# Expert weights queued two pairs at a time, rows moved in pairs of sub-blocks, first four sub-blocks picked by TensorE

### What does this kernel compute?

```python
N_EXPERTS, TOP_K, D_EXPERT = 16, 2, 512
def hybrid_layer(x, ...):
    ...                                   # recurrence and attention -> mix
    x = layer_norm(DN_ALPHA * x + mix @ w_out, ln1_g, ln1_b)
    f = moe_ffn(x.reshape(bsz * seq, d), router_w, router_bias, w_exp_gate, w_exp_up, w_exp_down)
    return layer_norm(DN_ALPHA * x + f.reshape(bsz, seq, d), ln2_g, ln2_b)

def moe_ffn(...):
    expert_idx, gates = route(x2, router_w, router_bias)     # 2 experts of one group per token
    ...                                   # rows sorted by expert into padded blocks
    hb = silu(xb @ w_exp_gate[e]) * (xb @ w_exp_up[e])
    yb = hb @ w_exp_down[e]
    ...                                   # rows gathered back, weighted by the gates, summed per token
```

### What was edited?

It does four things. SyncE waits, before it issues a weight pair, until the pair two before it has landed, so at most two are in the queues (from the fourth expert on; the first three experts are loaded as before). ScalarE issues stores and fetches only in every second sub-block, two of each at once, stores ahead of fetches; a pair waits until the previous pair of its kind has landed. `xg` and `yb` have eight buffers each instead of four. TensorE picks the rows of sub-blocks 0 to 3 (before: 0 and 1), and SyncE fetches sub-blocks 4 to 7 after the scatter. The rest of the diff is the counting that goes with it, and places in SBUF.

```diff
@@ -151,14 +151,14 @@
-        xg = at(179, "xg", [P, 4, WIDE])
...
-        yb = at(187, "yb", [P, 4, WIDE])
-        choose = at(191, "choose", [P, 2, TT, SUB])
...
+        xg = at(179, "xg", [P, 8, WIDE])
+        yb = at(187, "yb", [P, 8, WIDE])
...
+        choose = at(199, "choose", [P, TT, P])
...
@@ -342,12 +342,22 @@
                     load(2, GATE_UP)
                     load(2, (4, 5))
                     sp.wait_ge(scat, 16 * 2 * TT * (ly + 1))
-                    sp.dma_start(xg[:, 2:3, :], lanes(xbuf[2:3])).then_inc(S["first_in"], 16)
+                    sp.wait_ge(*due("xgd", 3))
+                    for k in range(4, 8):
+                        sp.dma_start(xg[:, k:k + 1, :], lanes(xbuf[k:k + 1])).then_inc(S["first_in"], 16)
+                        if k % 2:
+                            sp.wait_ge(*due("first_in", 16 * (k - 3)))
+                            sp.sem_inc(xg_in, 32)
+                    before = [(DEEP - 1, 4), (DEEP - 1, 5)]
                     for e in range(DEEP, N_EXP):
-                        sp.wait_ge(*due("gu_free", e - DEEP + 1))
-                        load(e, GATE_UP)
-                        sp.wait_ge(*due("dn_free", e - DEEP + 1))
-                        load(e, (4, 5))
+                        for t in GATE_UP + (4, 5):
+                            if t == GATE_UP[0]:
+                                sp.wait_ge(*due("gu_free", e - DEEP + 1))
+                            if t == 4:
+                                sp.wait_ge(*due("dn_free", e - DEEP + 1))
+                            sp.wait_ge(*landed(ly, *before.pop(0)))
+                            load(e, (t,))
+                            before.append((e, t))
                     if ly < DEPTH - 1:
                         sp.wait_ge(*due("gu_free", N_EXP - 1))
                         for n in range(RA):
...
@@ -594,11 +604,11 @@
                     m.then_inc(S["cntd"], 1)
 
 
-                    def pick_rows(which):
+                    def pick_rows(which, b):
 
                         for i in range(TT):
                             for j in range(LANES):
-                                m = nc.tensor.matmul(bank[3][j * SUB:(j + 1) * SUB, 0:WIDE], choose[:, which, i, :], x[:, i, j * WIDE:(j + 1) * WIDE], start=(i == 0), stop=(i == TT - 1))
+                                m = nc.tensor.matmul(bank[b][j * SUB:(j + 1) * SUB, 0:WIDE], choose[:, i, which * SUB:(which + 1) * SUB], x[:, i, j * WIDE:(j + 1) * WIDE], start=(i == 0), stop=(i == TT - 1))
                         m.then_inc(S["xrd"], 1)
 
                     def turn_x(rows):
...
@@ -655,7 +665,8 @@
                             if e == 0:
                                 with pe.If(b < 1):
                                     pe.wait_ge(*due("chosen1", 1))
-                                    pick_rows(1)
+                                    for which, b_ in ((1, 3), (2, 1), (3, 6)):
+                                        pick_rows(which, b_)
                                     pe.wait_ge(*due("xgd", 2))
                                     turn_x(xg[:, 1, :])
                                 with pe.If(b > 0):
...
@@ -887,27 +897,33 @@
                     def fetch():
 
                         act.wait_ge(xg_in, x_goal)
-                        act.dma_start(xg[:, bass.ds(act.snap(xslot, min_val=0, max_val=3), 1), :], lanes(xbuf[bass.ds(act.snap(xrow, min_val=0, max_val=MAX_SUBS + 2), 1)])).then_inc(xg_in, 16)
-                        act.reg_add(x_goal, x_goal, 16)
-                        act.reg_add(xrow, xrow, 1)
-                        act.reg_add(xslot, xslot, 1)
-                        act.reg_mod(xslot, xslot, 4)
+                        for _ in range(2):
+                            act.dma_start(xg[:, bass.ds(act.snap(xslot, min_val=0, max_val=7), 1), :], lanes(xbuf[bass.ds(act.snap(xrow, min_val=0, max_val=MAX_SUBS + 6), 1)])).then_inc(xg_in, 16)
+                            act.reg_add(xrow, xrow, 1)
+                            act.reg_add(xslot, xslot, 1)
+                        act.reg_add(x_goal, x_goal, 32)
+                        act.reg_mod(xslot, xslot, 8)
 
                     def store():
 
+                        act.wait_ge(scat, 16 * 2 * TT * (ly + 1))
                         act.wait_ge(S["yevd"], gy)
                         act.wait_ge(yst, y_goal)
-                        act.dma_start(lanes(xbuf[bass.ds(act.snap(yrow, min_val=0, max_val=MAX_SUBS - 1), 1)]), yb[:, bass.ds(act.snap(yslot, min_val=0, max_val=3), 1), :]).then_inc(yst, 16)
-                        act.reg_add(y_goal, y_goal, 16)
-                        act.reg_add(gy, gy, 1)
-                        act.reg_add(yrow, yrow, 1)
-                        act.reg_add(yslot, yslot, 1)
-                        act.reg_mod(yslot, yslot, 4)
-
-                    act.reg_mov(xrow, 3)
-                    act.reg_mov(xslot, 3)
+                        for _ in range(2):
+                            act.dma_start(lanes(xbuf[bass.ds(act.snap(yrow, min_val=0, max_val=MAX_SUBS), 1)]), yb[:, bass.ds(act.snap(yslot, min_val=0, max_val=7), 1), :]).then_inc(yst, 16)
+                            act.reg_add(yrow, yrow, 1)
+                            act.reg_add(yslot, yslot, 1)
+                        act.reg_add(y_goal, y_goal, 32)
+                        act.reg_add(gy, gy, 2)
+                        act.reg_mod(yslot, yslot, 8)
+
+                    act.reg_mov(xrow, 8)
+                    act.reg_mov(xslot, 0)
                     act.reg_mov(yrow, 0)
                     act.reg_mov(yslot, 0)
+                    act.reg_mov(odd, 0)
+                    act.reg_add(gy, g, 2)
+                    act.reg_add(x_goal, x_goal, 96)
                     act.wait_ge(*due("xrd", 1))
                     nc.scalar.activation(xg[:, 0, :], bank[3][:, 0:WIDE], ACT.Copy).then_inc(S["xgd"], 1)
                     act.reg_add(gt, g, ly)
...
@@ -919,15 +935,18 @@
                         with act.Fori(0, blocks) as b:
                             act.wait_ge(S["gud"], g)
                             nc.scalar.activation(sg[0:2 * SUB, :], bank[0][2 * SUB:P, 0:WIDE], ACT.Silu).then_inc(S["sgs"], 1)
-                            if e == 0:
-                                act.wait_ge(scat, 16 * 2 * TT * (ly + 1))
-                            fetch()
-                            if e == 0:
-                                with act.If(b > 0):
+                            with act.If(act.snap(odd, min_val=0, max_val=1) < 1):
+                                if e == 0:
+                                    with act.If(b > 0):
+                                        store()
+                                        fetch()
+                                else:
                                     store()
-                            else:
-                                store()
+                                    fetch()
                             act.reg_add(g, g, 1)
+                            act.reg_add(odd, odd, 1)
+                            act.reg_mod(odd, odd, 2)
+                    act.reg_add(gy, g, 0)
                     store()
                     act.wait_ge(xg_in, x_goal)
                     act.wait_ge(yst, y_goal)
...
@@ -1285,15 +1305,19 @@
                     link(tt(gate[:, TT:2 * TT], w2, wr, ALU.mult))
                     def take_y():
 
+                        dve.reg_alu(y_goal, y_k, 1, ALU.logical_shift_right)
+                        dve.reg_mul(y_goal, y_goal, 32)
+                        dve.reg_add(y_goal, y_goal, y_base)
                         dve.wait_ge(S["yd"], gy)
                         dve.wait_ge(yst, y_goal)
-                        nc.vector.tensor_copy(yb[:, bass.ds(dve.snap(yslot, min_val=0, max_val=3), 1), :].rearrange("p o n -> p (o n)"), bank[5][:, 0:WIDE]).then_inc(S["yevd"], 1)
+                        nc.vector.tensor_copy(yb[:, bass.ds(dve.snap(yslot, min_val=0, max_val=7), 1), :].rearrange("p o n -> p (o n)"), bank[5][:, 0:WIDE]).then_inc(S["yevd"], 1)
                         dve.reg_add(gy, gy, 1)
-                        dve.reg_add(y_goal, y_goal, 16)
+                        dve.reg_add(y_k, y_k, 1)
                         dve.reg_add(yslot, yslot, 1)
-                        dve.reg_mod(yslot, yslot, 4)
+                        dve.reg_mod(yslot, yslot, 8)
 
                     dve.reg_mov(yslot, 0)
+                    dve.reg_mov(y_k, 0)
                     dve.wait_ge(*due("nbd", 1))
                     for e in range(N_EXP):
                         blocks = dve.value_load(nblk[0:1, e:e + 1], min_val=1, max_val=SEQ // SUB)
...
@@ -1305,6 +1329,10 @@
                                 with dve.If(b < 1):
                                     dve.wait_ge(*due("xrd", 2))
                                     nc.vector.tensor_copy(xg[:, 1, :], bank[3][:, 0:WIDE]).then_inc(S["xgd"], 1)
+                                    dve.wait_ge(*due("xrd", 4))
```

(66 more changed lines are left out.)

### What did one profiled run look like?

One profiled execution on the slowest core, in us unless ns is written; L12 is line 12 of the kernel. 1 busy time (PEld: TensorE's weight loads), 2 busy tenths in 40 slices (PEclk: granted clock), 3 DMA queues, 4 the chain that ended last, 5 costly groups with the idle time before them and its releaser, 6 DMA issues.

```text
span 1431.7 us, 27133 instructions
## 1 busy us (share of the span) xinstructions
PE 1105.8 (77%) x10612; PEld 714.1 (50%) x10612; DVE 518.0 (36%) x1007; ACT 300.3 (21%) x503; POOL 139.6 (10%) x154
## 2 busy tenths in 40 slices
PE   7999989975677688678189999899576786786770
PEld 6786667732343244334068866677333343443340
DVE  5375675710111111112753756657011111111026
ACT  4236453310000000000322375533000000000001
POOL 1200000110000000000622001001100000000007
PEclk9999999986898889879579999999878798898795
DMA  9422025857865757753412220257677576676614
GB/s 372 166 74 74 30 89 235 326 204 306 340 259 227 303 208 292 285 210 130 180 59 88 74 74 30 89 235 323 278 291 290 212 300 276 224 297 265 234 42 176
DMA packets 68553, 292.21 MB, mean 204 GB/s; under 512 B 6264, under 2 KB 27256, under 8 KB 43384
## 3 DMA queue, kind: packets, MB, share of 16 engines
q1 hardware_dynamic: 42744, 253.33, 45.5%
q10 hardware_dynamic: 21120, 20.97, 4.5%
q0 software_dynamic: 4608, 16.78, 3.1%
HBM read 263.27 MB, written 27.79 MB: 203 GB/s over the span
## 4 chain that ended last, share of the span: by engine, by line
DMA 40%; PE 37%; issue 10%; DVE 8%; ACT 2%; POOL 1%; ACTq 1%; POOLq 0%; DVEq 0%; SPq 0%
DMA xbuf<-yb 34%; PE bank L625 8%; PE bank L375 6%; PE bank L376 6%; PE bank L377 6%; PE bank L636 4%; DMA xg<-xbuf 3%; DVE x L1333 2%; PE bank L485 1%; DMA xbuf<-x,small 1%; DMA yg<-xbuf,small 1%; PE bank L673 1%; PE bank L477 1%; PE bank L476 1%; POOL xbuf L1393 1%
## 5 line engine op out<-in xcount | busy, mean ns | idle before, releaser
L625 PE MATMUL bank<-ring,xt 128*32 128x256 f32 x5120 | 337.5, 422 | 6.3 <-issue 4.7
L1303 DVE TENSOR_TENSOR hb<-bank,sg 64x256 f32<-64x256 f32 x80 | 33.3, 417 | 607.9 <-ACT sg L921 607.9
L625 PEld LDWEIGHTS bank<-ring,xt 128*32 128x32 f32 x5120 | 181.8, 121 | 136.9 <-issue 56.3
L921 ACT ACTIVATE sg<-bank 64x256 f32<-64x256 f32 x80 | 30.5, 381 | 708.9 <-DMA xbuf<-yb 366.4
L636 PE MATMUL bank<-ring,ht 128*32 128x256 f32 x2560 | 170.9, 412 | 0.8 <-DVE yb L1290 0.7
L673 PE MATMUL bank<-cst,hb 128*128 128x128 f32 x160 | 40.6, 341 | 120.7 <-DVE hb L1303 120.4
L636 PEld LDWEIGHTS bank<-ring,ht 128*32 128x32 f32 x2560 | 80.5, 117 | 65.8 <-issue 29.8
L375 PE MATMUL bank<-xt_hi,hi_a 128*128 128x512 f32 x272 | 108.4, 398 | 2.9 <-DVE xt_lo L972 2.9
L376 PE MATMUL bank<-xt_lo,hi_a 128*128 128x512 f32 x272 | 107.0, 393 | 0.0
L377 PE MATMUL bank<-xt_hi,lo_a 128*128 128x512 f32 x272 | 106.9, 393 | 0.0
L1401 POOL COPY xs<-xg 128x256 f32 x78 | 31.2, 401 | 723.7 <-DMA xg<-xbuf 507.9
(11 more groups left out here) (222 smaller groups left out, 1379.5 us busy)
## 6 DMA issues: line engine op xcount, KB each, us to landing
ring<-we_in SPq DMA_DIRECT2D x192, 1024.0 KB, 10.5
raw_a<-wm_in SPq DMA_DIRECT2D x54, 512.0 KB, 3.7
xg<-xbuf ACTq DMA_DIRECT2D x80, 128.0 KB
xbuf<-yb ACTq DMA_DIRECT2D x80, 128.0 KB
xbuf<-cst SPq DMA_DIRECT2D x13, 512.0 KB, 8.7
raw_a<-wm_in SPq DMA_DIRECT2D x16, 384.0 KB, 3.1
lnbc<-ln_in SPq DMA_DIRECT2D x4, 1024.0 KB, 8.4
x<-x_in SPq DMA_DIRECT2D x4, 512.0 KB, 6.2
```

The costliest lines, as they stand in the source:

```text
L625: m = nc.tensor.matmul(bank[0][j * SUB:(j + 1) * SUB, 0:WIDE], xt[:, k % 2, k // 2, :], chunk(e, 4 * (1 - j // 2) + k // 2)[:, c0:c0 + WID ...
L921: nc.scalar.activation(sg[0:2 * SUB, :], bank[0][2 * SUB:P, 0:WIDE], ACT.Silu).then_inc(S["sgs"], 1)
L1303: nc.vector.tensor_tensor(hb[0:2 * SUB, :], bank[0][0:2 * SUB, 0:WIDE], sg[0:2 * SUB, :], ALU.mult).then_inc(S["hbd"], 1)
```

### What were the times without the change?

| | |
|---|---|
| median of three runs | 1432.44 us (1429.16 to 1433.34) |
| profiled execution, its own time | 1433.5 us |
| its span, granted TensorE clock | 1431.7 us, 0.88 |
| PE, DVE, ACT, POOL busy | 77%, 36%, 21%, 10% of the span |
| DMA | 292.21 MB, mean 204 GB/s |
| chain of waits, by engine | DMA 40%, PE 37%, issue 10%, DVE 8% |
| chain of waits, largest by line | store `xbuf<-yb` 34%, matmul L625 8% |

### What did the forecast say?

Row moves, slowed by queued weights, were taken to bound the expert stage; afterwards weights plus rows, 20.9 us per expert. Saving 159 us there and 16 at the start gave 1432 - 175 = 1257 us, range 1200 to 1345.

### What happened to the run time?

Run time went down by 3.6%.

| | before | after |
|---|---|---|
| median | 1432.89 us | 1381.57 us (1377.17 to 1384.4) |
| ratio to before | | 0.9637 (95% interval 0.9608 to 0.9666) |
| span of the profiled execution, granted clock | 1431.7 us, 0.88 | 1375.4 us, 0.899 |
| median from issue to landing of a 1 MB weight pair | 10.5 us | 7.4 us |

The kernel is faster by 51 us, where 175 had been forecast, and lies outside the forecast range. The page of the profile after: the chain by engine and by line, and one line of the DMA issues (KB each, median us to landing).

What follows compares the result with a forecast made beforehand.

Steps and rivals of the forecast that it cites:

- the steady stage: Expert stage, 13 streamed experts in two layers: 20.9 us per expert instead of 27.0, 26 x 6.1 = 159 us saved.
- the start of the stage: Sub-blocks 2 and 3 run during the scatter's landing and first fetch, less 3 us for picks: some 8 us per layer, 16 in all.
- the diagnosis: Expert stage: row moves, not TensorE, set the end; stores of 15.13 and 15.27 us are slow because weights fill the queues.
- The step that failed: Two-pair weight cap and paired row moves, a store awaited two sub-blocks after issue, should take it off ScalarE's path.
- Rows were given 4.6 us per expert: Per expert 2.5 stores and 2.5 fetches, two at once: about 1.25 pair slots of 3.7 us, 4.6 us, added to weights.
- Weights were given 16.3 us per expert: An expert's six pairs, 6.29 MB at the weight queue's 5.40 MB in 14 us, need 16.3 us.
- The sum: Per streamed expert: weights 16.3 us plus rows 4.6 us, added because weights hardly let rows pass, gives 20.9 us.
- the period before: Kernel before: the chain returns to the store of `yb` once per expert, 27.0 us apart (536.37 to 563.38).
- The way to slower: Two pairs cannot fill the engines: at 10 us per pair, 390 us per layer, about 1510 us in all; slower 0.08.

### Why the prediction had the direction right and the size wrong

The forecast was 175 us: 159 from the steady stage, where a cap of two weight pairs and row moves in pairs should take row moves off ScalarE's path and leave 20.9 us per expert instead of 27.0, and 16 from the start of the stage. The measured 51 us came the other way round: nearly all from the first 13 of a layer's 40 sub-blocks, little from the steady pace. So the sign was right by the diagnosis, but the gain did not come from where the forecast put it.

**Main cause of the gain: the cap.** With the cap undone the changed kernel took 1442.0 us, 60 us more than with it and no faster than the kernel before (ratio 1.0063); the cap put alone into the kernel before gave 1396.01 us, 35 us less. It works because it breaks up the bursts in which the weights fill the 16 DMA engines (97.7% in the first one). In 28 us at the start of the stream the rows got 305 packets through beside twelve queued pairs, and 785 beside two; with pairs of rows but no cap it was 348, so the cap did this and not the deeper row queue. That the row moves were held up by queued weights was the forecast's diagnosis, and it stands: with an eighth of the streamed weight bytes the stage of the first layer took 289.5 us instead of 374.2.

**The step that failed: that a cap of two pairs takes the row moves off the path.** It exchanges one wait for another. A store of one sub-block mostly took 15 us beside a full burst; a fetch of a pair takes 17 to 21 us beside the capped stream, and ScalarE may not issue the next pair before. Between 340 and 560 us the SiLU's waits ended by row moves sum to 122 us where they were 150, and TensorE's wait for the SiLU product rose from 40.5 to 53.1 us, while its 21.3 us of waiting for rows went away. The pace from the 13th to the 37th sub-block went from 9.7 to 9.4 us, not to 8.4 (20.9 / 2.5). With the cap alone and rows moved singly it was 9.3, so the pairs, which were to take the stores off the path, did nothing for it.

**The terms that were mis-sized.** Rows were given 4.6 us per expert, with four moves at once in the 3.7 us of a single move without weights beside it. But an expert's five moves are 640 packets: at the 80 per us that the rows reached alone they need 8 us, and at the 28 per us of the capped stream 22.9 us by this estimate, nearly the whole measured period of 23.6 us (2.5 sub-blocks of 9.4). Weights were given 16.3 us per expert, at the 386 GB/s of the uncapped burst; with two in flight a pair took 7.4 us to land, so 3.7 us each and 22 us per expert. The sum let the two follow each other at their full speeds; in fact they ran side by side, each for nearly the whole period. And the period before was misread: in the 27.0 us between the two stores that it was read from (536.4 to 563.4 us) three SiLU products were made (at 540.2, 553.3 and 560.9 us), 9.0 us each, while the sum was made for an expert of 2.5 sub-blocks. The mean pace of 9.7 us makes 24.2 us of these, so the 26 periods had 73 us less to give than was reckoned.

**The start was under-estimated.** The two more sub-blocks picked by TensorE were reckoned to save 8 us per layer while the scatter lands. That size came out: to the 4th sub-block, the last picked one, the kernel saved 8.8 us in the mean of the two layers (7.4 with the cap undone). But to the 5th it saved 12.5 us, and 11 more to the 13th, where the twelve pairs of experts 3 and 4 had flooded the queues. The second part needs the cap: with it undone, the 5th sub-block still came early (35.6 us in the mean, against 46.2 before) and the 13th as late as before (136 against 134).

**The way to slower was real, at half the cap.** The forecast feared that too few pairs in flight leave the engines unfilled. With two that did not set the end: TensorE showed no wait for weights between 340 and 560 us. With one it did: 5.5 us per pair, TensorE waiting 82.7 us for weights in that stretch, 1591.13 us in all.

**What the rows compete for.** In two stretches of full bursts the weight queue passed 5.0 and 5.7 packets of 8 KB for each row packet of 1 KB; with weight packets cut to 4 KB it was 6.1, and the row packets rose from 9.2 to 16.2 per us. The time fell from 1381.57 to 1354.51 us with the cap and from about 1427 to 1409.24 us without it. The engines thus share nearly by number of packets and not by bytes, as far as these two sizes show in full bursts. Beside two weight pairs in flight only 1.4 weight packets passed for each row packet (1067 to 785); that the weight queue runs empty for moments there, as its share of 81.8% of the engines suggests, is not shown. The Trainium skill, "DMA: Bandwidth & Descriptors", section "Queues, rings and completion order", says that each DMA engine takes its queues in turn and changes only at packet boundaries, a packet there being a group of descriptors; the nearly constant ratio in full bursts agrees with a turn counted in descriptors, while the size of such a group is not shown by any run here.

Open: the picks, the four rows fetched ahead and the eight buffers were not put apart; beside the cap they and the pairs of rows bring 14 us together (1396.01 to 1381.57; as ratios to the kernel before, measured with each, 0.9751 and 0.9637), and without the cap they cost some 10 (ratio 1.0063). Whether a second pair of rows in flight would free ScalarE was not tried. The runs give little ground to expect much of it: from rows singly to rows in pairs, both with the cap, the steady pace did not improve (9.3 and 9.4 us).

### What carries over to other kernels?

When small transfers starve behind a large prefetch, limit the prefetch to few transfers in flight, but to enough that the consumer stays fed, and count both sides: here the uncapped stream, two in flight and one gave 1442, 1382 and 1591 us (three and four were not tried). Smaller packets in the large stream gave the small one a larger share of full bursts here, and a shorter time with and without the cap. And price a repeated stage by its mean pace over the whole stage, not by one period that looks typical, and a transfer by its duration beside the traffic that it will meet. A long wait of an engine off the path says little by itself: ask whether the bottleneck engine stands still for it, as TensorE did for 53.1 of 220 us after the change and for 3.8 of 160 us with an eighth of the weights, while ScalarE's waits for rows went on in both.

### What did the runs show of the hardware?

Beside row moves, a 1 MB weight pair took a median of 4.8 us from issue to landing when it was alone in its queue, 7.4 us with two in flight, and 10.5 us uncapped. Two in flight gave 276 GB/s of weights in the 28 us at the start of the stream, the full burst 396. The granted clock was 0.85 in the mean of a stretch where TensorE was busy 72% of the time, standing still in between, and 1.00 where it was busy 93%.
